# One decoder layer on one core: the sample states and outputs moved between the tiles of the out-projection

### What is the reference?

```python
mod = silu(c) @ w_ada + b_ada                    # 6 vectors of 1024: 12 chunks of 512
sh1, sc1, g1, sh2, sc2, g2 = split(mod, 6)
h = rmsnorm(x, norm1) * (1 + sc1) + sh1
q, k, v, g, u = split(h @ w_in)                  # 4 heads of 64 (q, k) and 128 (v)
# prompt: chunks of 128 tokens;  sample: c = 1, each token with its own s0
s_new = exp(lg * c) * s0 + einsum('jhd,jhe,jh->hde', k, v, tail_decay)
o = inner + cross                                # sample: q @ s_new
o = silu(g) * (o - mean(o)) / sqrt(var(o) + EPS) # per head
p = (mean of last w rows of u - u) @ w_pool * pool_scale   # w = 2, 4, 8, 16
x = x + g1 * (concat([o, p]) @ w_out)
h = rmsnorm(x, norm2) * (1 + sc2) + sh2
x = x + g2 * moe(h)                              # 64 experts, top 8, and a shared one
y = rmsnorm(x, norm_f)
```

### What was edited?

The pool products now come together (three banks in turn), then the broadcasts, and the out-projection's first tile follows. The outer products of the sample tokens put two heads side by side in column tiles (4 steps in place of 8) and stand between tiles 0 and 1; the sample output puts four heads in column tiles and stands behind tile 1; its normalization is done for all heads in one tile of 128 columns, and one transpose (`o_transposes(4)`) follows tile 2. Chunks 8 and 9 of the modulation move into the gate and pool projection, 10 and 11 are loaded earlier. Some buffers move, and the waits with them.

```diff
...
-        ada_at = ([M, M + 4096, W, W + 4096] + 4 * [M + 8 * NTOK + 4 * (PAD + NTOK)] + 2 * [hT_at] + 2 * [W + 8192])
+        ada_at = ([M, M + 4096, W, W + 4096] + 6 * [M + 8 * NTOK + 4 * (PAD + NTOK)] + 2 * [hT_at])
...
+        POOL_BANKS = (1, 2, 5)
...
-            sp.wait_ge(s_adam, 7)
-            load_ada(7)
+            for c in (7, 8, 9):
+                sp.wait_ge(s_adam, c)
+                load_ada(c)
...
             sp.wait_ge(s_qkvm, NT)
-            load_ada(8)
             sp.dma_start(w_out, I["w_out"][0].rearrange("(k p) n -> p k n", p=P)).then_inc(s_wout, 16)
-            sp.wait_ge(s_adam, 9)
-            load_ada(9)
+            load_ada(10)
             sp.wait_ge(s_stv, 16)
             sp.dma_start(O["ret_p"][0, 0].rearrange("(a b) d v -> (b d) a v", b=2), St).then_inc(s_store, 16)
             sp.dma_start(arena[:, LATE_AT:LATE_AT + C_ALL - C_W], I["consts"][:, C_W:C_ALL]).then_inc(s_late, 16)
-            sp.wait_ge(s_snew, 16)
+            sp.wait_ge(s_adam, 11)
+            load_ada(11)
+            sp.wait_ge(s_snew, 4)
+            sp.wait_ge(s_outer, 4)
+            sp.wait_ge(s_pc, 8)
+            sp.dma_start(w_rt, I["w_router"][0].rearrange("(p k) e -> p k e", k=KD)).then_inc(s_rt, 16)
...
             sp.wait_ge(s_cat, NT)
-            sp.wait_ge(s_pm, 8)
-            sp.wait_ge(s_pc, 8)
-            sp.wait_ge(s_outer, 8)
             sp.wait_ge(s_o, NT)
-            sp.wait_ge(s_store, 16 * 8)
-            sp.dma_start(w_rt, I["w_router"][0].rearrange("(p k) e -> p k e", k=KD)).then_inc(s_rt, 16)
+            sp.wait_ge(s_store, 16 * 6)
             for i, name in enumerate(("w_sh_gate", "w_sh_up")):
                 sp.dma_start(sh_gu[:, i],
                              I[name][0].rearrange("(p k) f -> p k f", k=KD)).then_inc(s_shw, 16)
             sp.dma_start(sh_dn, I["w_sh_down"][0].rearrange("(p k) n -> p k n", k=2)).then_inc(s_shw, 16)
 
-            load_ada(10)
...
-                    pe.wait_ge(s_modv, c - 1)
+                    pe.wait_ge(s_modv, c if c >= 10 else c - 1)
...
-                if i in (1, 5, 9, 13):
-                    ada_rows(4 + i // 4)
+                if i in (1, 3, 6, 9, 11, 14):
+                    ada_rows(4 + (1, 3, 6, 9, 11, 14).index(i))
...
+                if t == 4:
+                    pe.wait_ge(s_h2Ts, 1)
+                    pe.transpose(bank[4][:, 0:P], on[:, 0:P], ident).then_inc(s_oT, 1)
+                    return
...
-                a, s2 = i // 4, i % 4
+                a, s4 = i // 2, i % 2
                 if i == 0:
                     pe.wait_ge(s_k8, 1)
                     pe.wait_ge(s_rot, 5)
                     pe.wait_ge(s_vs, 5)
+                    pe.wait_ge(s_kTs, 5)
                 if i >= 2:
-                    pe.wait_ge(s_snew, 2 * (i - 1))
-                for j in range(2):
-                    s = 2 * s2 + j
-                    ins = mm(bank[i % 2][:, j * 256:(j + 1) * 256], kd8[:, s, a * P:(a + 1) * P],
-                             v_sb[0:NS, 0, a * 256:(a + 1) * 256], start=True, stop=True)
+                    pe.wait_ge(s_snew, i - 1)
+                for j in range(4):
+                    for b in range(2):
+                        h = 2 * a + b
+                        ins = mm(bank[4 + i % 2][64 * b:64 * b + 64, j * P:(j + 1) * P],
+                                 kd8[:, 4 * s4 + j, h * 64:(h + 1) * 64], v_sb[0:NS, 0, h * P:(h + 1) * P],
+                                 start=True, stop=True, tile_position=(0, 64 * b))
                 ins.then_inc(s_outer, 1)
+
+            def sample_out():
+
+                pe.wait_ge(s_snew, 4)
+                pe.wait_ge(s_qm, 1)
+                pe.wait_ge(s_on, 4)
+                for s in range(NS):
+                    for h in range(H):
+                        ins = mm(bank[6][32 * h:32 * h + NS, 0:P], qTm[:, h, s * 8:(s + 1) * 8], S0[:, s, h // 2, :],
+                                 start=(s == 0), stop=(s == NS - 1), tile_position=(0, 32 * h))
+                ins.then_inc(s_o, 1)
...
-                if i >= 2:
-                    pe.wait_ge(s_pc, i - 1)
-                mm(bank[(2, 5)[i % 2]][:, 0:HALF], w_pool[:, g, :], pT[:, g, f * HALF:(f + 1) * HALF],
+                if i >= 3:
+                    pe.wait_ge(s_pc, i - 2)
+                mm(bank[POOL_BANKS[i % 3]][:, 0:HALF], w_pool[:, g, :], pT[:, g, f * HALF:(f + 1) * HALF],
                    start=True, stop=True).then_inc(s_pm, 1)
...
-            outer(0)
-            outer(1)
-            pool_product(0)
-            pool_product(1)
-
-            pe.wait_ge(s_vs, 4)
+            for i in range(8):
+                pool_product(i)
             pe.wait_ge(s_stv, 16)
             broadcast(2, 2)
             broadcast(4, 3)
             o_transposes(3)
-            for i in (2, 3):
-                pool_product(i)
-                outer(i)
-            pe.wait_ge(s_bcs, 8)
-            ada_rows(8)
+            broadcast(3, 4)
             qk_transposes(4)
-            for i in range(4, 8):
-                pool_product(i)
-                outer(i)
-            ada_rows(9)
-            pe.wait_ge(s_snew, 16)
-            pe.wait_ge(s_qm, 1)
-            pe.wait_ge(s_on, 4)
-            for h in range(H):
-                for s in range(NS):
-                    ins = mm(bank[6][0:NS, h * P:(h + 1) * P], qTm[:, h, s * 8:(s + 1) * 8], S0[:, s, h // 2, :],
-                             start=(s == 0), stop=(s == NS - 1))
-            ins.then_inc(s_o, 1)
-            pe.wait_ge(s_modv, 10)
-            broadcast(3, 4)
-            o_transposes(4)
 
 
             def out_tile(t):
@@ -1039,27 +1031,33 @@
             pe.wait_ge(s_pc, 8)
             pe.wait_ge(s_bcs, 10)
             pe.wait_ge(s_wout, 16)
-            pe.wait_ge(s_cat, NT)
+            pe.wait_ge(s_cat, 4)
             def router(t):
 
                 pe.wait_ge(s_h2Ts, t + 1)
                 if t == 0:
                     pe.wait_ge(s_rt, 16)
+                    pe.wait_ge(s_on, 5)
                 for k in range(KD):
                     ins = mm(bank[6 if t < 3 else 7][0:ROWS[t], t * NE:(t + 1) * NE], hT[:, k, tcols(t)], w_rt[:, k, :],
                              start=(k == 0), stop=(k == KD - 1))
                 ins.then_inc(s_rm, 1)
 
             out_tile(0)
+            ada_rows(10)
+            for i in range(4):
+                outer(i)
             out_tile(1)
-            ada_rows(10)
+            ada_rows(11)
+            sample_out()
+            pe.wait_ge(s_snew, 4)
             h2_tile(0)
             out_tile(2)
             router(0)
+            o_transposes(4)
+            pe.wait_ge(s_cat, NT)
             h2_tile(1)
             out_tile(3)
-            pe.wait_ge(s_modv, 11)
-            ada_rows(11)
             router(1)
             h2_tile(2)
...
-            pool_copy(0)
-            pool_copy(1)
+            for i in range(8):
+                pool_copy(i)
             act.wait_ge(s_p8, 1)
             broadcast_copies(2, bcG)
             broadcast_copies(3, bcA)
-            pool_copy(2)
-            pool_copy(3)
+            broadcast_copies(4, bcB)
             qkT_copies(4)
-            for i in range(4, 8):
-                pool_copy(i)
-            act.wait_ge(s_lv, 5)
-            A(lrs[0:NS], lrs[0:NS], ACT.Sqrt).then_inc(s_ls, 1)
             act.wait_ge(s_rot, 5)
             act.wait_ge(s_consts, 16)
             A(ones16, const("ones"), ACT.Copy)
             A(tri16, const("tri"), ACT.Copy).then_inc(s_ones, 1)
-            broadcast_copies(4, bcB)
             for t in range(NT):
                 R = ROWS[t]
                 act.wait_ge(s_x2, 2 * t + 2)
                 A(squares[0:R, :], x_sb[0:R, t, :], ACT.Square, accum_out=ss[0:R, t:t + 1]).then_inc(s_ssq2, 1)
                 act.wait_ge(s_var2, t + 1)
                 A(rstd[0:R, t:t + 1], rstd[0:R, t:t + 1], ACT.Sqrt).then_inc(s_std2, 1)
+                if t == 1:
+                    act.wait_ge(s_lv, 5)
+                    A(lrs[:, 0:1], lrs[:, 0:1], ACT.Sqrt).then_inc(s_ls, 1)
...
-                if i in (1, 5):
-                    add_ada(4 + i // 4)
-            add_ada(6)
+                if i in (1, 3, 6):
+                    add_ada(4 + (1, 3, 6).index(i))
 
             dve.wait_ge(s_rows, 64)
             for g in range(4):
                 ch.do(V.tensor_reduce(psum8[:, g * P:(g + 1) * P], pool_rows[g].rearrange("p (r c) -> p c r", c=P), AX_X, ALU.add))
-            add_ada(7)
+            for c in (7, 8, 9):
+                add_ada(c)
...
+            dve.wait_ge(s_qTz, 5)
+            TT(qTm.rearrange("p h (s m) -> p h s m", m=8), qTz[:, :, 0:NS].unsqueeze(2).broadcast_to([P, H, 8, 8]),
+               const("eye8").rearrange("p (s m) -> p s m", m=8).unsqueeze(1).broadcast_to([P, H, 8, 8]), ALU.mult).then_inc(s_qm, 1)
+
+            def sample_states():
+
+                dve.wait_ge(s_state, 64)
+                for i in range(4):
+                    a, s4 = i // 2, i % 2
```

(92 more changed lines are left out.)

### What does the profiler show before the change?

The page is one execution under the profiler, slowest core; times in us unless marked ns, Lnnn a source line. Parts: engine busy times, 40 slices in busy tenths (PEclk is TensorE's granted clock), DMA queues, the critical chain, the costliest instruction groups (busy, mean ns, idle before and its releaser), DMA issues. The chain is left out here.

```text
span 1077.1 us, 13338 instructions
## 1 busy us (share of the span) xinstructions
PE 914.4 (85%) x4794; PEld 422.9 (39%) x4794; DVE 342.8 (32%) x907; ACT 186.4 (17%) x383; POOL 161.7 (15%) x130
## 2 busy tenths in 40 slices
PE   3699999899999989999997997978978888987710
PEld 0277645444455444433442332333323333432200
DVE  2724243642436632222222222221211222211137
ACT  0511010110113112111121111111111111111113
POOL 0000440000001001222211221221111211111123
PEclk9789999958999989999998999998989899998865
DMA  9976000346125767899999999899999999988652
GB/s 285 401 266 195 12 0 1 139 183 218 65 98 185 314 247 277 328 364 395 369 370 387 371 366 382 331 378 351 380 387 380 380 356 373 376 318 327 256 179 79
DMA packets 67256, 298.07 MB, mean 277 GB/s; under 512 B 9371, under 2 KB 14699, under 8 KB 41829
## 3 DMA queue, kind: packets, MB, share of 16 engines
q1 hardware_dynamic: 53878, 260.94, 61.7%
q0 software_dynamic: 13312, 36.27, 12.8%
HBM read 277.46 MB, written 33.04 MB: 288 GB/s over the span
## 5 line engine op out<-in xcount | busy, mean ns | idle before, releaser
L1073 PE MATMUL bank<-arena 128*32 128x512 f32 (+2 forms) x1616 | 371.5, 629 | 69.6 <-DMA arena<-in_w_exp_up 56.7
L1073 PEld LDWEIGHTS bank<-arena 128*32 128x32 f32 (+2 forms) x1616 | 122.8, 140 | 276.1 <-issue 270.4
L1095 PE MATMUL bank<-arena 128*32 128x512 f32 (+2 forms) x808 | 177.3, 600 | 2.2 <-ACT arena L1400 2.2
L750 POOL DMA_INDIRECT moe_sums<-arena x44 | 73.3, 1667 | 348.9 <-DVE arena L1905 319.0
L1095 PEld LDWEIGHTS bank<-arena 128*32 128x32 f32 (+2 forms) x808 | 58.4, 134 | 85.6 <-issue 81.1
L738 POOL DMA_INDIRECT arena<-h_rows,arena x46 | 47.2, 1027 | 226.2 <-DVE arena L1889 191.0
L1729 DVE COPY arena<-bank 128x512 f32<-128x512 f32 x48 | 33.3, 693 | 142.2 <-PE bank L1095 120.1
L1714 DVE TENSOR_TENSOR arena<-arena,bank 128x256 f32<-128x256 f32 x48 | 20.3, 423 | 181.8 <-ACT arena L1394 181.8
L833 PEld LDWEIGHTS bank<-arena 128*128 128x128 f32 (+1 forms) x440 | 56.8, 194 | 44.3 <-issue 31.4
L833 PE MATMUL bank<-arena 128*128 128x128 f32 (+1 forms) x440 | 64.3, 291 | 9.3 <-DVE arena L1520 7.0
L1400 ACT ACTIVATE arena<-bank 128x256 f32<-128x256 f32 (+1 forms) x49 | 18.7, 381 | 258.9 <-PE bank L1084 255.3
(11 more groups left out here) (234 smaller groups left out, 632.0 us busy)
## 6 DMA issues: line engine op xcount, KB each, us to landing
arena<-in_w_exp_gate SPq DMA_DIRECT2D x64, 1024.0 KB
arena<-in_w_exp_up SPq DMA_DIRECT2D x64, 1024.0 KB
arena<-in_w_exp_down SPq DMA_DIRECT2D x64, 1024.0 KB
arena<-in_w_ada SPq DMA_DIRECT2D x12, 2048.0 KB, 10.9
arena<-in_w_in SPq DMA_DIRECT2D x2, 4096.0 KB, 23.2
arena<-in_w_out SPq DMA_DIRECT2D x1, 4096.0 KB, 19.2
arena<-moe_sums SPq DMA_DIRECT2D x8, 512.0 KB, 7.2
arena<-in_x_prompt SPq DMA_DIRECT2D x4, 512.0 KB, 12.7
```

The source lines that it names most:

```text
L750: pool.indirect_dma_start(out=sums, out_offset=bass.IndirectOffsetOnAxis(ap=sidx[:, par:par + 1], axis=0), in_=Y[:, (par + NT) % 2, :], in ...
L1073: ins = mm(out[c:c + m], xT[:, k, c:c + m], gu_w[q][:, :, k, :], start=(k == 0), stop=(k == KD - 1), tile_position=(0, c))
L1095: ins = mm(bank[2 + f][c:c + m, :], aT[:, par, k, c:c + m], dn_w[q][:, k, f * 512:(f + 1) * 512], start=(k == 0), stop=(k == 1), tile_posi ...
```

### What were the times without the change?

| What | Before |
|---|---|
| time, median of 3 runs | 1079.2 us (1077.8 to 1080.23) |
| the profiled execution: time, span | 1078.94 us, 1077.1 us |
| busy: TensorE, VectorE, ScalarE, GpSimd | 914.4, 342.8, 186.4, 161.7 us |
| granted TensorE clock, 155 to 205, 205 to 265 and 265 to 320 us | 1.00, 0.69, 1.00 of full speed |
| share of the DMA engines, 205 to 265 and 265 to 320 us | 0.60, 0.30 |
| share of the DMA engines, 460 to 700 and 700 to 1020 us | 0.99, 0.95 |
| products of one modulation chunk on TensorE (320 us, 227 us) | 1.91 us, 3.60 us |
| first expert's weight load issued | 337.34 us |

### Faster or slower?

The edit saved 0.54% of the run time.

The changed kernel takes 1074.0 us (median of 12 runs, 1068.5 to 1075.8) against 1079.2 us before (12 runs): the ratio is 0.9946, 95% interval 0.9932 to 0.9959. It is faster by about 5.3 us, 0.5%.

The account below looks back on a forecast made before the run. TensorE was taken to bound the kernel where the change acts. Terms of -31, +15 and +8 us sum to -8 us, giving 1070 us, 8 times in 10 between 1060 and 1081.

Parts of the forecast that it names:

- The way from the out-projection to the end: Expert weights stream only after the out-projection, so time saved before that point should reach the kernel's end nearly whole.
- Less work ahead of the first tile, -31 us: Between last retention product and first out-projection tile only pool products, broadcasts and transposes remain; tile starts 31 us earlier.
- The out-projection grows by 15 us: TensorE stands about 6 us between tiles 0 and 1, restarts at a lower clock; the stretch grows about 15 us.
- The projection grows by 8 to 9 us: Gate and pool projection: 4 us of products for chunks 8 and 9, plus two load stalls of 2 to 3 us.
- The sum: Whole kernel: 31 us saved ahead of the out-projection, 15 us returned in it, 8 us in the projection: -8 us.
- the strongest way to slower: Stalls drop the gate and pool projection's clock, much of its 59.9 us at half speed: about 1090 us; slower 0.16.
- the two terms that give time back: Growth of the out-projection stretch, about 15 us, and of the gate and pool projection, 8 to 9 us.

### Why was the prediction right, and where its sizes were off?

**The main cause.** The kernel became 5.3 us faster because the sample tokens' outer products and outputs run in column tiles, which takes less of TensorE's time, and because their results then lie on all partitions, so that four state updates stand for 16 and one norm for four. With the column tiles undone and the sample work ahead of the first out-projection tile the kernel took 1084.0 us; with them, in the same place, 1070.6 us: 13.4 us. Most of it is products: the outer products took 14.2 us without column tiles and 7.4 with them, the sample output 8.6 and 3.6; what follows the output, the norm and its transposes, took 4.2 and 2.6 us.

The rest of the change gives about 8 us of that back. The move of modulation chunks 8 and 9 into the gate and pool projection, done alone on the kernel before, took 1086.3 us against 1078.2 us beside it, so there it costs 8.2 us; the changed kernel without this move was not run, and neither were the column tiles alone in the kernel before. Setting the sample work between the tiles, rather than ahead of them, gains nothing that shows: 1074.0 against 1070.6 us. That it costs these 3.4 us isn't settled, as the intervals overlap. Closing up the pool products isn't resolved either: with the chunks moved alone the kernel took 1086.3 us, with the pool products closed up and the sample work, without column tiles, behind them 1084.0 us. That these steps add up to -4.1 us, beside the -5.3 of the medians, is no check of them: they lead by the same medians from the kernel before to the changed one, and the rest is the difference between two medians of the kernel before, 1079.2 and 1078.2 us.

The prediction does not name the column tiles. It was right in where the time would go, stretch by stretch, and silent on what makes the sample work shorter.

**The way from the out-projection to the end.** The prediction held that time won before the end of the out-projection reaches the end of the kernel nearly whole, since the stream of expert weights starts only there. That is right: in seven kernels whose out-projection ends between 316.0 and 336.6 us the profiled time less that moment lies between 749.9 and 752.5 us.

**Less work ahead of the first tile, -31 us.** Measured -32.0: from the last retention product to the first tile it takes 17.6 us in place of 49.6. The pool products, paced by ScalarE, ended 8.1 us after that product (forecast 7.7), and broadcasts and transposes took 9.5 us (forecast 11). The step was right in mechanism and size, with some luck in the size: in the kernel with two outer-product steps behind tile 1 the same instructions took 21.6 us, at a granted clock of 0.58 in place of 0.74. And it doesn't say what each removal is worth: 14.5 us of the 32 went behind tile 0 with the sample work, which made the out-projection longer by 16.9 us; 15.6 us (47.7 to 32.1) lie between the kernels without and with column tiles, 13.2 of them behind the first outer product. That leaves 1.9 us for the two chunks and the pool products.

**The out-projection grows by 15 us.** Measured +16.7. TensorE stood for 7.0 us between tiles 0 and 1 (predicted about 6), for VectorE, which does tile 0's rows and a chunk's sum before the first state update. With two of the four outer-product steps put behind tile 1 the wait and the low clock after it were gone, the out-projection took 78.2 us in place of 88.7 and the kernel 1067.0 us. The wait was 7.0 of these 10.5 us; two steps at 1.96 in place of 3.68 us and tile 1 at 14.0 in place of 16.4 us make 4.0 more, and the delayed steps' other places give about half a microsecond back.

**The projection grows by 8 to 9 us.** Measured +9.3 (67.5 to 76.8), but not of the parts foreseen. The two chunks took 1.91 us each at full clock, as forecast. A load of 10.9 us less the 7.5 us of two steps is 3.4 us of stall by the prediction's own figures, not its 2 to 3; measured were waits of 2.26 and 1.19 us, since these loads landed about 9.4 and 8.3 us after their issue. About 2 us more are the lower clock after the first wait: it was 0.71 from 77 to 80 us and 0.93 from 80 to 92, one chunk's products took 2.62 us, and the projection's own products took 61.4 us in place of 59.9. The sum put this clock at nothing and had it only as the strongest way to slower, a projection that runs at half speed, which did not come. So the total came near by some luck: the waits were shorter than forecast and a term was missing. (With the sample work ahead of the first tile and the chunks at the same steps, the products after the wait ran at full clock and the projection took 75.7 us.) With the chunks spaced three steps apart the projection took 72.7 us and the kernel 1068.1 us.

**The sum.** -31 + 15 + 8 = -8 was forecast; -32.0 + 16.7 + 9.3 is -6.0; the projection began 0.8 us later in the profiled execution, so its out-projection ends 5.2 us earlier, and the medians show -5.3. The profiled executions themselves differ by 3.7 us only, as the way from there to the end took 752.5 us in place of 751.0. What was mis-sized is the two terms that give time back, each 1 to 2 us too small; that is why 1074 us lies in the range and not at its middle.

**The clock and the column tiles.** After the 7.0 us of standing the granted clock was 0.50, that is 1.2 GHz, and it was back at 1.00 in the course of tile 1. The Trainium skill, "TensorE: Matmul & The Clock Gate", section "What's actually happening", says that the clock is gated by how busy the engine has been and has two states, 1.2 and 2.4 GHz; the trace agrees for this wait, with two outer-product steps at 1.96 us (clock 1.00) and 3.68 us (0.50). The Trainium skill, "TensorEngine Tiling (Array Packing)", section "Theoretical Speedup", gives up to four times for a small dimension of at most 32; here the sample output, four heads in four column tiles, took 1.93 us at clock 1.00 where one head after another had taken 7.45 us at 0.96, 3.9 times less.

### What carries over to other kernels?

When small pieces of work are moved off a serial stretch, price separately what makes them shorter and what only puts them elsewhere: here column tiles gave 13.4 us, while the new places gave nothing that shows, or cost. A piece set between two large products must not need an engine that is still busy with the first one's result; two outer-product steps put one tile later cost no wait, and the kernel took 1067.0 us in place of 1074.0. And where chunks share one load buffer, space them evenly and by what a load needs to land: with three steps between all of them the projection took 72.7 us in place of 76.8, though one wait of 1.70 us was left. Both mendings together were not run.

### What did the runs show of the hardware?

Taking work out of a stretch of short, dependent products can leave it as long as it was. With two chunks of 3.60 us each taken away it became 1.5 us shorter, the granted clock fell from 0.68 to 0.62 and the products left ran longer (the sample output 9.56 us in place of 7.45).

A TensorE that the profile shows busy without a gap need not have the high clock. With the sample work ahead of the first tile and the column tiles undone it was busy for 16.20 of 16.20 us, with outer products over 8 rows and broadcasts over 9, and the granted clock was 0.50, that is 1.2 GHz.

The same instructions get different clocks in different executions without being touched: the four broadcast products ahead of tile 0 took 4.13 us in the changed kernel and 7.19 us where only the order behind tile 0 was changed. That alone is 3 us, more than half of the change's 5.3 us. Each kernel was profiled once, so whether this goes with the program or with the single execution is open. Single executions of the changed kernel lie between 1068.5 and 1075.8 us; whether this is the reason was not tried.
